# Compressing network's first layer with the key blocks as the stationary operand

## The chip, the cores and the metric

The kernel runs on one core of one Trainium2 chip. The metric is the device time of one execution in microseconds. Three executions of the kernel before took 3116.51, 3121.00 and 3122.85 us; the median is 3121.0 us.

## The reference, cut to what matters

The program is four transformer-like blocks one after the other, for one sequence of 512 tokens. The change lies in the last block, a sparse attention whose keys and values are first *compressed*: overlapping blocks of 32 tokens (a new one every 16 tokens, 31 blocks in all) are flattened and put through a small network of two layers, once for keys and once for values, for each of 2 groups. In outline:

```
blocks  = x[starts[:, None] + arange(32)] + position      # per group: 31 blocks of 32 tokens x 128 features
hidden  = silu(blocks.reshape(31, 32*128) @ w1 + b1)       # w1: 4096 x 256, one for keys, one for values
out     = hidden @ w2                                      # w2: 256 x 128
```

With 2 groups there are 62 blocks for keys and 62 for values. The first layer sums over 4096 numbers, that is 32 chunks of 128, one chunk for each token of a block. All of it is in float32.

## The kernel before, in words

Each engine has its own list of instructions, written out by hand; semaphores tie the lists together. No planner or scheduler reorders anything. Matrix products with the big weights are done in three passes over a float32 number split into a high and a low part (`product`, lines 486 to 491): ScalarE (ACT) makes the high part of a 128x1024 slab of weights (line 441), GpSimd (POOL) the low part (line 464), and TensorE (PE) runs the three products, with 512 columns moving. `SPLIT` is 3: three slabs are held in split form, so a slab is prepared while the ones before it are used.

The function `compress_and_project` (line 3270) interleaves two jobs. `project(u)`, for u from 0 to 15, projects queries and keys of the attention: 8 chunks of 3 products, 24 products with 512 moving columns. `compress(u)` does a sixteenth of the compressing network's first layer: 4 chunks (`li`) of 128 x 256 weights, steps 0 to 7 for the keys, 8 to 15 for the values. Before the change the weights are stationary, in two halves `m` of 128 columns, and the 62 block columns move (line 3339): 8 instructions in a step, each summing into its own PSUM bank `2 * kind + m`. VectorE (DVE) builds the 62 columns x 4 chunks that a step uses, from the keys or values plus a position (line 3312). The loop `project(u + 1)`, `compress(u)` runs to u = 13; then come `compress(14)`, the first half of `project(15)`, `compress(15)` and the second half of `project(15)`. The second layer follows (lines 3356 and 3360). So there are 16 compressing steps in 15 places: steps 13 and 14 touch.

On ScalarE each turn of its loop waits for `project(u)`, makes the high part of the slab three ahead, and copies the finished projection from PSUM (line 3420 or 3421). At u = 9 and at u = 15 it also applies Silu with the bias to the first layer's sums (line 3372), which lie with the 256 hidden units on the partitions, as the second layer wants them. SyncE's queue (SP) loads the weights of step u + 2 when step u is through.

Two other places of the program appear below because they show prices: `pool_mixer` (line 3027), products whose stationary operand changes between 128 and 64 rows and between 128 and 64 columns, and the per-head lift (line 2316), with 64 stationary columns.

Of the kernel before, what the change touches and what calls it, by code (L numbers as in the profile page):

```python
# [25 lines left out]
ACT = mybir.ActivationFunctionType  # L26

P = 128
# [3 lines left out]
KT = D // P  # L32
# [289 lines left out]
class Core:  # L322


    def __init__(self, nc, ctx, dram):
        self.nc, self.dram = nc, dram
        self.ctx = ctx
        sb = lambda n, s, dt=F32: ctx.enter_context(nc.sbuf_tensor(n, s, dt))
        self.ring = sb("ring", [P, RING, SLAB])
        self.w_hi = sb("w_hi", [P, SPLIT, SLAB], F32R)  # L330
        self.w_lo = sb("w_lo", [P, SPLIT, SLAB], F32R)
        self.h = sb("h", [P, KT, SEQ])
        self.x_hi = sb("x_hi", [P, KT, SEQ], F32R)
        self.x_lo = sb("x_lo", [P, KT, SEQ], F32R)
        self.r_hi = sb("r_hi", [P, 2, SEQ], F32R)
        self.r_lo = sb("r_lo", [P, 2, SEQ], F32R)
        self.inv = sb("inv", [P, SEQ])
        self.mem_hi = sb("mem_hi", [P, KT, NMEM], F32R)
        self.mem_lo = sb("mem_lo", [P, KT, NMEM], F32R)
        self.cst = sb("cst", [P, CONST_N])  # L340
        self.vec = sb("vec", [P, VEC_TOTAL])
        self.arena_n = (nc.sbuf_top - nc.sbuf_base) // 4 - 8
        self.arena = sb("arena", [P, self.arena_n])
        self.ps = ctx.enter_context(nc.psum_tensor("ps", [P, 8, SEQ], F32))
        names = ("product_done", "evacuated", "squares_done", "pairs_done", "sum_done", "root_done", "vec_chain",
                 "pool_chain", "act_step", "dve_step", "pe_step", "pe_step2", "pool_step", "dve_read", "scores_done",
                 "biased", "exp_done", "diag_done", "turned", "turned_copied", "out_done", "out_copied", "tmp_ready",
                 "high_done", "split_done", "raw_done", "hi_done", "lo_done", "x_ready", "h_written", "row_part",
                 "row_done", "row_read", "conv_gated", "conv_done", "conv_copied", "conv_squared", "conv_silu", "mix_done", "inverted", "cmp_copied", "cmp_cleared", "pool_copied", "row_high", "row_low", "cst_loaded", "vec_loaded", "bias_loaded", "feed_high", "feed_ready", "feed_squared", "feed_added",
                 "feed_summed", "feed_rooted", "feed_inverted", "gate_scaled", "up_scaled", "frev_negated", "frev_made", "frev_copied",  # L350
                 "lam_dots", "values_centred", "ret_squared", "ret_summed", "ret_rooted", "ret_normed", "closing_spread", "lam_sum", "lam_exp", "mem_squared", "mem_summed",
                 "mem_rooted", "mem_inverted", "mem_scaled", "mem_rounded", "mem_ready", "p_high", "p_low", "proj_done",
                 "proj_part", "proj_read", "rope_swapped", "rope_added", "roped", "factor_ready", "lifted", "lift_copied", "sub_squared", "sub_summed",
                 "sub_rooted", "sub_inverted", "sub_spread", "sub_made", "sub_applied")
        self.s = {n: Signal(ctx.enter_context(nc.semaphore(n))) for n in names}
        self.slab_loaded = [ctx.enter_context(nc.semaphore(f"slab_loaded{i}")) for i in range(RING)]
        self.x_loaded = [ctx.enter_context(nc.semaphore(f"x_loaded{i}")) for i in range(4)]
        self.aux = Signal(ctx.enter_context(nc.semaphore("aux_loaded")))
        self.stored = Signal(ctx.enter_context(nc.semaphore("stored")))
        self.cmp_loaded = [Signal(ctx.enter_context(nc.semaphore(f"cmp_loaded{i}"))) for i in range(2)]  # L360
        self.loaded = self.highs = self.lows = 0
        self.lows_taken = None
        self.slab_end = []
        self.early, self.early_after, self.late = [], [], []
        self.bank_read = [None] * 8
# [2904 lines left out]
def compress_and_project(k, kc, vc, kcmp, vcmp, spread, scr, w1, evacuate, after, second_loaded):  # L3270
# [6 lines left out]
    x = k.at(scr, 2, 4 * m2)  # L3277
    hid = k.at(scr + 512, 4, 64)
    w2 = k.at(scr + 768, 4, P)
    ready, part, hidden, second = s["dve_step"], s["pe_step"], s["act_step"], s["pe_step2"]  # L3280
    done, read, copied = s["product_done"], s["evacuated"], s["cmp_copied"]
    first, n = STREAM_AT["nsaqk"]
# [4 lines left out]
    with Stage(nc) as block:  # L3287
# [28 lines left out]
        @block.tensor  # L3316
        def _(pe):
            def project(u, c0=0, c1=KT):
                hi, lo = k.slab(pe, first + u, P)
                if c0 == 0:  # L3320
                    if u >= 4:
                        pe.wait_ge(read.handle, read.at(u - 3))
                    else:
                        k.bank(pe, 4 + u)
                for c in range(c0, c1):
                    ins = k.product(k.ps[:, 4 + u % 4, :], (hi[:, c, :], lo[:, c, :]),
                                    (k.x_hi[:, c, :], k.x_lo[:, c, :]), c == 0, c == KT - 1)
                if c1 == KT:
                    ins.then_inc(done.handle, 1)

            def compress(u):
                kind = u // 8
                pe.wait_ge(k.cmp_loaded[u % 2].handle, 16 * (u // 2 + 1))
                pe.wait_ge(ready.handle, ready.at(u + 1))
                for li in range(4):
                    for m in range(2):
                        if u % 8 == 0 and li == 0:
                            k.bank(pe, 2 * kind + m)
                        ins = nc.tensor.matmul(k.ps[:, 2 * kind + m, 0:m2], w1[u % 2][:, li, m * P:(m + 1) * P],  # L3339
                                               x[:, u % 2, li * m2:(li + 1) * m2], start=(u % 8 == 0 and li == 0),  # L3340
                                               stop=(u % 8 == 7 and li == 3))
                ins.then_inc(part.handle, 1)


            project(0)
            for u in range(n - 2):
                project(u + 1)
                compress(u)
            compress(n - 2)
            project(n - 1, 0, KT // 2)  # L3350
            compress(n - 1)
            project(n - 1, KT // 2, KT)
            pe.wait_ge(hidden.handle, hidden.at(4))
            pe.wait_ge(*second_loaded)
            for c in range(2):
                ins = nc.tensor.matmul(k.ps[:, 0, 0:m2], w2[:, c, :], hid[:, c, 0:m2], start=(c == 0), stop=(c == 1))
            ins.then_inc(second.handle, 1)
            for g in range(2):
                for c in range(2):
                    ins = nc.tensor.matmul(k.ps[0:NCMP, 1 + g, 0:P], hid[:, 2 + c, g * NCMP:(g + 1) * NCMP], w2[:, 2 + c, :],  # L3360
                                           start=(c == 0), stop=(c == 1))
                ins.then_inc(second.handle, 1)

        @block.scalar
        def _(act):
            for u in range(n):
                k.high(act, first + u + SPLIT)
                if u == 9 or u == n - 1:
                    kind = u // 10
                    act.wait_ge(part.handle, part.at(8 * kind + 8))  # L3370
                    for m in range(2 * kind, 2 * kind + 2):
                        nc.scalar.activation(hid[:, m, 0:m2], k.ps[:, m, 0:m2], ACT.Silu,
                                             bias=k.v("cmp_b1", m)).then_inc(hidden.handle, 1)
                act.wait_ge(done.handle, done.at(u + 1))
                k.high(act, first + u + 1 + SPLIT)
                evacuate(u, k.ps[:, 4 + u % 4, :]).then_inc(read.handle, 1)
            k.all_high(act)
            act.wait_ge(second.handle, second.at(1))
            nc.scalar.copy(kcmp[:, 0:m2], k.ps[:, 0, 0:m2]).then_inc(copied.handle, 1)
            act.wait_ge(cleared.handle, cleared.at(3))  # L3380
            for g in range(2):
                act.wait_ge(second.handle, second.at(2 + g))
                for h in range(2 * g, 2 * g + 2):
                    ins = nc.scalar.copy(vcmp[32 * h:32 * h + NCMP, :], k.ps[0:NCMP, 1 + g, 0:P])
                ins.then_inc(copied.handle, 1)
# [4 lines left out]
    for b in range(4):  # L3390
        k.bank_read[4 + b] = read.token(n - 3 + b)
    copied.advance(3)
    for g, v in ((ready, n), (part, n), (hidden, 4), (second, 3), (done, n), (read, n)):
        g.advance(v)


# [164 lines left out]
```

## Time and profile before

| | |
|---|---|
| median of three executions | 3121.0 us |
| the profiled execution | 3123.11 us, its span 3121.8 us |
| PE busy | 3020.9 us, 97% of the span |
| PE weight loads (PEld) busy | 2450.7 us, 79% |
| DVE, ACT, POOL busy | 41%, 38%, 35% |
| DMA queue's share of 16 engines | 27.9% |

A matmul's record spans its whole passage, so neighbouring records overlap; what a matmul costs in a stream is the distance from one start to the next. A float32 product that isn't split appears as two records of the same line (a pair of passes, each with its own weight load), so 128 instructions of line 3339 are 256 records. "128*62" in a row is rows by columns of the stationary operand, "128x512" what moves. A merged row covers many records: its first number is the start of the first one, the second the time from there to the end of the last.

### The profile page before, as it was taken

The page shows a single profiled execution, that of the slowest core. Times are in us where ns is not written, and L with a number is a line of the kernel's source. Part 1 is how long each engine was busy: PE and PEld are TensorE (multiplying, and loading weights), DVE is VectorE, ACT ScalarE, POOL GpSimd, SP SyncE. Part 2 cuts the span into 40 slices and gives each one's busy share as a digit, 9 for nine tenths or more (in the row PEclk, how much of TensorE's full clock was granted, in tenths as well). Part 3 has the DMA queues.
Part 4 walks back from the last instruction along what each step waited for, and adds up shares of the span by engine and source line. Part 5 has one row for each costly group of instructions (what it writes and reads, how often), then busy time and mean ns, then how long its engine had stood idle before and what let it go on. Part 6 is the DMA issues. An engine that isn't in the chain of part 4 may idle for free.

```text
span 3121.8 us, 35762 instructions
## 1 busy us (share of the span) xinstructions
PE 3020.9 (97%) x14184; PEld 2450.7 (79%) x14184; DVE 1288.3 (41%) x2303; ACT 1194.1 (38%) x2092; POOL 1106.5 (35%) x465
## 2 busy tenths in 40 slices
PE   8999999899999999999989999998999999999998
PEld 6888777678888878888758888887767878877787
DVE  5311288724121261121794232155734243347542
ACT  3322365743232342222423233245333343257522
POOL 4444432014444344444103444443423432320143
PEclk9999999999999999999999999999999999999999
DMA  4333332013332333333212333333322334410122
GB/s 149 95 95 95 96 109 87 1 35 101 101 95 95 92 98 95 94 101 95 91 54 95 101 95 100 96 95 93 124 61 80 96 116 144 143 48 1 35 95 75
DMA packets 78186, 278.25 MB, mean 89 GB/s; under 512 B 8599, under 2 KB 9495, under 8 KB 77636
## 3 DMA queue, kind: packets, MB, share of 16 engines
q1 hardware_dynamic: 78020, 275.96, 27.9%
q8 instruction: 113, 1.85, 0.2%
q14 instruction: 53, 0.43, 0.0%
HBM read 273.78 MB, written 6.08 MB: 90 GB/s over the span
## 4 chain that ended last, share of the span: by engine, by line
PE 86%; DVE 10%; ACT 2%; issue 1%; POOL 0%; DMA 0%; ACTq 0%; SPq 0%; DVEq 0%; POOLq 0%
PE ps L489 25%; PE ps L490 25%; PE ps L491 25%; DVE arena L2633 2%; PE ps L1759 1%; PE ps L1730 1%; DVE arena L2015 1%; PE ps L3339 1%; PE ps L1744 1%; PE ps L2683 1%; PE ps L2166 1%; PE ps L2180 1%; DVE w_lo L474 1%; PE ps L3132 1%; DVE arena L2099 1%
## 5 line engine op out<-in xcount | busy, mean ns | idle before, releaser
L464 POOL TENSOR_TENSOR w_lo<-ring,w_hi 128x1024 fp32r<-128x1024 f32 x449 | 1091.9, 2434 | 1884.5 <-ACT w_hi L441 1884.5
L489 PE MATMUL ps<-x_hi,w_hi 128*128 128x512 f32 x2168 | 857.7, 396 | 29.4 <-DVE x_lo L875 13.1
L491 PE MATMUL ps<-x_hi,w_lo 128*128 128x512 f32 x2168 | 847.6, 391 | 0.0
L490 PE MATMUL ps<-x_lo,w_hi 128*128 128x512 f32 x2168 | 847.3, 391 | 0.0
L441 ACT CAST w_hi<-ring 128x1024 fp32r<-128x1024 f32 x473 | 494.1, 1046 | 727.5 <-PE ps L491 721.9
L489 PEld LDWEIGHTS ps<-x_hi,w_hi 128*128 128x128 f32 x2168 | 409.2, 189 | 121.5 <-issue 21.7
L490 PEld LDWEIGHTS ps<-x_lo,w_hi 128*128 128x128 f32 x2168 | 409.5, 189 | 88.5 <-issue 4.1
L491 PEld LDWEIGHTS ps<-x_hi,w_lo 128*128 128x128 f32 x2168 | 409.1, 189 | 86.3
L489 PE MATMUL ps<-r_hi,w_hi 128*128 128x512 f32 x1120 | 436.4, 390 | 0.0
L490 PE MATMUL ps<-r_lo,w_hi 128*128 128x512 f32 x1120 | 435.9, 389 | 0.0
L491 PE MATMUL ps<-r_hi,w_lo 128*128 128x512 f32 x1120 | 435.7, 389 | 0.0
L1144 DVE TENSOR_TENSOR r_lo<-arena,r_hi 128x512 fp32r<-128x512 f32 x136 | 101.0, 747 | 575.4 <-ACT r_hi L1139 575.4
L1139 ACT CAST r_hi<-arena 128x512 fp32r<-128x512 f32 x136 | 83.8, 621 | 473.6 <-PE ps L491 473.6
L489 PEld LDWEIGHTS ps<-r_hi,w_hi 128*128 128x128 f32 x1120 | 210.4, 188 | 44.1 <-issue 0.2
L490 PEld LDWEIGHTS ps<-r_lo,w_hi 128*128 128x128 f32 x1120 | 210.4, 188 | 43.7
L491 PEld LDWEIGHTS ps<-r_hi,w_lo 128*128 128x128 f32 x1120 | 210.4, 188 | 43.6
L1402 DVE TENSOR_TENSOR arena<-ps,inv 128x512 f32<-128x512 f32 x88 | 60.9, 693 | 375.4 <-PE ps L491 375.4
L1374 ACT ACTIVATE arena<-arena 128x512 f32<-128x512 f32 x88 | 55.6, 632 | 407.5 <-DVE arena L1400 407.5
L1400 DVE TENSOR_TENSOR arena<-ps,inv 128x512 f32<-128x512 f32 x88 | 60.8, 691 | 284.5 <-PE ps L491 284.3
L3198 DVE TENSOR_TENSOR arena<-arena 128x512 f32<-128x512 f32 x32 | 74.0, 2314 | 98.4 <-ACT arena L1099 98.4
L489 PE MATMUL ps<-mem_hi,w_hi 128*128 128x512 f32 (+1 forms) x240 | 89.4, 372 | 5.7 <-POOL w_lo L464 5.6
L490 PE MATMUL ps<-mem_lo,w_hi 128*128 128x512 f32 (+1 forms) x240 | 88.4, 368 | 0.0
(302 smaller groups left out, 3283.5 us busy)
## 6 DMA issues: line engine op xcount, KB each, us to landing
ring<-in_stream SPq DMA_DIRECT2D x473, 512.0 KB, 3.5
arena<-in_cmp_w SPq DMA_DIRECT2D x16, 512.0 KB, 3.7
frev_copies<-frev SPq DMA_DIRECT2D x16, 240.0 KB
arena<-frev_copies SPq DMA_DIRECT2D x1, 3072.0 KB, 13.0
h<-in_x SPq DMA_DIRECT2D x4, 512.0 KB, 7.6
out<-arena SPq DMA_DIRECT2D x4, 512.0 KB
arena<-in_p SPq DMA_DIRECT2D x2, 512.0 KB
arena<-in_mem SPq DMA_DIRECT2D x1, 1024.0 KB
```

The source lines that it names most:

```text
L441: self.nc.scalar.copy(self.w_hi[:, n % SPLIT, :], self.ring[:, n % RING, :]).then_inc(self.s["high_done"].handle, 1)
L464: self.nc.gpsimd.tensor_tensor(self.w_lo[:, n % SPLIT, :], self.ring[:, n % RING, :], self.w_hi[:, n % SPLIT, :].bitcast(F32), ALU.subtrac ...
L489: nc.tensor.matmul(out, a[0], b[0], start=start, stop=False)
L490: nc.tensor.matmul(out, a[0], b[1], start=False, stop=False)
L491: return nc.tensor.matmul(out, a[1], b[0], start=False, stop=stop)
L1139: k.nc.scalar.copy(k.r_hi[0:w, i % 2, :], self.x[0:w, self.order[i], :]).then_inc(self.his.handle, 1)
L1144: k.nc.vector.tensor_tensor(k.r_lo[0:w, i % 2, :], self.x[0:w, self.order[i], :], k.r_hi[0:w, i % 2, :].bitcast(F32), ALU.subtract).then_i ...
L1374: nc.scalar.activation(hidden[:, f, :], hidden[:, f, :], ACT.Silu).then_inc(gate.handle, 1)
L1400: nc.vector.tensor_tensor(hidden[:, f, :], k.ps[:, base + 2 * (f % 3), :], inv, ALU.mult).then_inc(gate_scaled.handle, 1)
L1402: nc.vector.tensor_tensor(up[:, f % 2, :], k.ps[:, base + 2 * (f % 3) + 1, :], inv, ALU.mult).then_inc(up_scaled.handle, 1)
L2633: k.vlink(nc.vector.scalar_tensor_tensor(dst, src, tap_weight(c, tap), dst, ALU.mult, ALU.add))
L3198: lambda m, gate: nc.vector.tensor_tensor(y[0:heights[m], m, :], y[0:heights[m], m, :], gate, ALU.mult),
```

## The change

The operands of the first layer change places. The 62 block columns are now stationary, and all 256 columns of weights move: 4 instructions in a step instead of 8, into one PSUM bank `kind`, with the sum lying as 62 partitions x 256. Since the second layer wants the hidden units on the partitions, the sum of a kind is copied by ScalarE to SBUF (`flat`), turned by two TensorE transposes into bank `2 + kind`, and only then goes through Silu. For the keys the copy stands in ScalarE's turn 9, the transposes behind `compress(10)`, and Silu in turn 11. For the values the copy follows `compress(15)`, the transposes stand six products later, six products before the end of `project(15)`.

```diff
             def compress(u):
...
-                for li in range(4):
-                    for m in range(2):
-                        if u % 8 == 0 and li == 0:
-                            k.bank(pe, 2 * kind + m)
-                        ins = nc.tensor.matmul(k.ps[:, 2 * kind + m, 0:m2], w1[u % 2][:, li, m * P:(m + 1) * P],
-                                               x[:, u % 2, li * m2:(li + 1) * m2], start=(u % 8 == 0 and li == 0),
-                                               stop=(u % 8 == 7 and li == 3))
+                if u % 8 == 0:
+                    k.bank(pe, kind)
+                for li in range(4):
+                    ins = nc.tensor.matmul(k.ps[0:m2, kind, 0:256], x[:, u % 2, li * m2:(li + 1) * m2], w1[u % 2][:, li, :],
+                                           start=(u % 8 == 0 and li == 0), stop=(u % 8 == 7 and li == 3))
                 ins.then_inc(part.handle, 1)
+
+            def turn(kind):
+                pe.wait_ge(flat_copied.handle, flat_copied.at(kind + 1))
+                k.bank(pe, 2 + kind)
+                for m in range(2):
+                    ins = nc.tensor.transpose(k.ps[:, 2 + kind, m * 64:m * 64 + m2], flat[0:m2, kind, m * P:(m + 1) * P],
+                                              k.c("ident")[0:m2, 0:m2])
+                ins.then_inc(flat_turned.handle, 1)
...
             for u in range(n - 2):
                 project(u + 1)
                 compress(u)
+                if u == 10:
+                    turn(0)
             compress(n - 2)
             project(n - 1, 0, KT // 2)
             compress(n - 1)
-            project(n - 1, KT // 2, KT)
+            project(n - 1, KT // 2, KT - 2)
+            turn(1)
+            project(n - 1, KT - 2, KT)
             pe.wait_ge(hidden.handle, hidden.at(4))
...
                 if u == 9 or u == n - 1:
                     kind = u // 10
                     act.wait_ge(part.handle, part.at(8 * kind + 8))
-                    for m in range(2 * kind, 2 * kind + 2):
-                        nc.scalar.activation(hid[:, m, 0:m2], k.ps[:, m, 0:m2], ACT.Silu,
-                                             bias=k.v("cmp_b1", m)).then_inc(hidden.handle, 1)
+                    nc.scalar.copy(flat[0:m2, kind, :], k.ps[0:m2, kind, 0:256]).then_inc(flat_copied.handle, 1)
+                if u == 11 or u == n - 1:
+                    kind = u // 12
+                    act.wait_ge(flat_turned.handle, flat_turned.at(kind + 1))
+                    for m in range(2):
+                        nc.scalar.activation(hid[:, 2 * kind + m, 0:m2], k.ps[:, 2 + kind, m * 64:m * 64 + m2], ACT.Silu,
+                                             bias=k.v("cmp_b1", 2 * kind + m)).then_inc(hidden.handle, 1)
```

How the instructions stand on TensorE in the last stretch of the stage, before (line 3339 is the first layer, 489 to 491 the projection, 3356 and 3360 the second layer):

```order
L491 MATMUL ps<-x_hi,w_lo 128x512
L3339 MATMUL ps<-arena 128x62 x8
L489 MATMUL ps<-x_hi,w_hi 128x512
L490 MATMUL ps<-x_lo,w_hi 128x512
L491 MATMUL ps<-x_hi,w_lo 128x512
L489 MATMUL ps<-x_hi,w_hi 128x512
L490 MATMUL ps<-x_lo,w_hi 128x512
L491 MATMUL ps<-x_hi,w_lo 128x512
```

And the same place with the change (3340 is the first layer, 3348 the transposes):

```order
L491 MATMUL ps<-x_hi,w_lo 128x512
L3340 MATMUL ps<-arena 62x256 x4
L489 MATMUL ps<-x_hi,w_hi 128x512
L490 MATMUL ps<-x_lo,w_hi 128x512
L491 MATMUL ps<-x_hi,w_lo 128x512
L489 MATMUL ps<-x_hi,w_hi 128x512
L490 MATMUL ps<-x_lo,w_hi 128x512
L491 MATMUL ps<-x_hi,w_lo 128x512
L3348 MATMUL ps<-cst,arena 128x62 x2
L489 MATMUL ps<-x_hi,w_hi 128x512
L490 MATMUL ps<-x_lo,w_hi 128x512
L491 MATMUL ps<-x_hi,w_lo 128x512
```

Eight instructions with 62 moving columns have become four with 256, whose result is 62 partitions high; six products behind them two transposes have come in. In the other 14 places only the first of these two things has changed, but for the pair of transposes behind `compress(10)`.

ScalarE around its turns 9 to 11, before (441 is the high part of a slab, 3420 the copy of a projection, 3372 Silu):

```order
L3420 ACTIVATE arena<-ps 128x512
L3372 ACT_TABLE_LOAD
L3372 ACTIVATE arena<-ps,vec 128x62 [waits pe_step]
L3372 ACTIVATE arena<-ps,vec 128x62
L441 CAST w_hi<-ring 128x1024 [waits product_done,slab_loaded2]
L3420 ACTIVATE arena<-ps 128x512
L441 CAST w_hi<-ring 128x1024 [waits product_done,slab_loaded0]
L3420 ACTIVATE arena<-ps 128x512
```

And with the change (3436 is the copy of a projection, 3383 the new copy of the sum, 3388 Silu):

```order
L3436 ACTIVATE arena<-ps 128x512
L3383 COPY arena<-ps 62x256 [waits pe_step]
L441 CAST w_hi<-ring 128x1024 [waits product_done,slab_loaded2]
L3436 ACTIVATE arena<-ps 128x512
L441 CAST w_hi<-ring 128x1024 [waits product_done,slab_loaded0]
L3436 ACTIVATE arena<-ps 128x512
L3388 ACT_TABLE_LOAD
L3388 ACTIVATE arena<-ps,vec 128x62 [waits cmp_turned]
L3388 ACTIVATE arena<-ps,vec 128x62
L441 CAST w_hi<-ring 128x1024 [waits product_done,slab_loaded1]
```

The table load and Silu have moved two turns down, and Silu waits for the transposes there, ahead of the high part of a slab.

## Rows read from the trace of the kernel before

**Rows 1.** The page: busy time of the engines, and the last chain by engine and line.
```profile
PE 3020.9 (97%) x14184; PEld 2450.7 (79%) x14184; DVE 1288.3 (41%) x2303; ACT 1194.1 (38%) x2092; POOL 1106.5 (35%) x465
...
PE 86%; DVE 10%; ACT 2%; issue 1%; POOL 0%; DMA 0%; ACTq 0%; SPq 0%; DVEq 0%; POOLq 0%
```
**Rows 2.** Windows: the whole interleaved stage, busy time of each engine in it.
```profile
2618.12:2734.00 115.88, 115.36 (x644) 99.83 (x643) 36.62 (x64) 27.89 (x42) 37.74 (x17) 1.00 0.49 173
```
**Rows 3.** Timeline of PE around one step: start, length, engine, line, names, shapes, count.
```profile
2632.43 0.39 PE L490 MATMUL ps<-x_lo,w_hi 128*128 128x512 f32 x1
2632.66 0.40 PE L491 MATMUL ps<-x_hi,w_lo 128*128 128x512 f32 x1
2632.89 1.89 PE L3339 MATMUL ps<-arena 128*128 128x62 f32 x16
2634.59 0.48 PE L489 MATMUL ps<-x_hi,w_hi 128*128 128x512 f32 x1
2634.91 0.40 PE L490 MATMUL ps<-x_lo,w_hi 128*128 128x512 f32 x1
```
**Rows 4.** Timeline of PE at the doubled step.
```profile
2720.29 3.68 PE L3339 MATMUL ps<-arena 128*128 128x62 f32 x32
2723.78 0.48 PE L489 MATMUL ps<-x_hi,w_hi 128*128 128x512 f32 x1
2724.10 0.39 PE L490 MATMUL ps<-x_lo,w_hi 128*128 128x512 f32 x1
```
**Rows 5.** Timeline of PE where unsplit float32 products with 256 columns stream.
```profile
1624.35 1.89 PE L2675 MATMUL ps<-arena 128*128 128x256 f32 x8
1626.07 3.65 PE L2698 MATMUL ps<-arena,cst 128*128 128x512 f32 x8
...
1594.20 26.88 PE L2683 MATMUL ps<-arena 128*128 128x512 f32 x62 [1.71 <-ACT arena L2643]
```
**Rows 6.** Timeline of the weight loads in `pool_mixer`: two passes of 512 to a shape.
```profile
2259.70 0.29 PEld L3027 LDWEIGHTS ps<-arena 64*128 64x128 f32 x2 [0.76 <-issue]
2260.76 0.19 PEld L3027 LDWEIGHTS ps<-arena 128*64 128x64 f32 x2 [0.76 <-issue]
2261.76 0.20 PEld L3027 LDWEIGHTS ps<-arena 64*64 64x64 f32 x4 [0.81 <-issue]
2262.76 0.19 PEld L3027 LDWEIGHTS ps<-arena 128*64 128x64 f32 x2 [0.81 <-issue]
2263.77 0.29 PEld L3027 LDWEIGHTS ps<-arena 64*128 64x128 f32 x2 [0.81 <-DVE arena L2002]
2264.82 0.30 PEld L3027 LDWEIGHTS ps<-arena 128*128 128x128 f32 x2 [0.76 <-issue]
2265.36 0.19 PEld L3027 LDWEIGHTS ps<-arena 128*128 128x128 f32 x1 [0.24 <-issue]
```
**Rows 7.** Timeline of PE from 64 stationary columns back to 128.
```profile
663.95 1.09 PE L2316 MATMUL ps<-arena 128*64 128x128 f32 x16 [0.46 <-ACT arena L2264]
664.97 0.50 PE L489 MATMUL ps<-r_hi,w_hi 128*128 128x512 f32 x1
665.31 0.40 PE L490 MATMUL ps<-r_lo,w_hi 128*128 128x512 f32 x1
```
**Rows 8.** Timeline of PE: 128 stationary columns, then 31.
```profile
2731.20 0.56 PE L3356 MATMUL ps<-arena 128*128 128x62 f32 x4
2731.69 1.06 PE L3360 MATMUL ps<-arena 128*31 128x128 f32 x8
```
**Rows 9.** Timeline of PE: a pair of transposes (L1560) in a stream.
```profile
2165.39 0.44 PE L1560 MATMUL ps<-cst,arena 128*128 128x128 f32 x2
2165.66 0.61 PE L1574 MATMUL ps<-arena 128*128 128x128 f32 x4
```
**Rows 10.** Timeline of ACT: Silu in both places, and a copy of 274 columns.
```profile
2678.43 1.28 ACT L3372 ACT_TABLE_LOAD   x1
2679.72 0.52 ACT L3372 ACTIVATE arena<-ps,vec 128x62 f32<-128x62 f32 x2
...
2728.57 0.52 ACT L3372 ACTIVATE arena<-ps,vec 128x62 f32<-128x62 f32 x2 [6.47 <-PE ps L3339]
...
2743.64 0.89 ACT L3425 COPY arena<-ps 128x274 f32<-128x274 f32 x2
```
**Rows 11.** Timeline of POOL: low parts of two neighbouring slabs.
```profile
2699.84 2.40 POOL L464 TENSOR_TENSOR w_lo<-ring,w_hi 128x1024 fp32r<-128x1024 f32 x1 [4.88 <-ACT w_hi L441]
2707.12 2.40 POOL L464 TENSOR_TENSOR w_lo<-ring,w_hi 128x1024 fp32r<-128x1024 f32 x1 [4.88 <-ACT w_hi L441]
```

More of the change, by code:

```diff
@@ L348, in __init__ @@
                  "high_done", "split_done", "raw_done", "hi_done", "lo_done", "x_ready", "h_written", "row_part",
-                 "row_done", "row_read", "conv_gated", "conv_done", "conv_copied", "conv_squared", "conv_silu", "mix_done", "inverted", "cmp_copied", "cmp_cleared", "pool_copied", "row_high", "row_low", "cst_loaded", "vec_loaded", "bias_loaded", "feed_high", "feed_ready", "feed_squared", "feed_added",
+                 "row_done", "row_read", "conv_gated", "conv_done", "conv_copied", "conv_squared", "conv_silu", "mix_done", "inverted", "cmp_copied", "cmp_flat", "cmp_turned", "cmp_cleared", "pool_copied", "row_high", "row_low", "cst_loaded", "vec_loaded", "bias_loaded", "feed_high", "feed_ready", "feed_squared", "feed_added",
                  "feed_summed", "feed_rooted", "feed_inverted", "gate_scaled", "up_scaled", "frev_negated", "frev_made", "frev_copied",
@@ L3279, in compress_and_project @@
     w2 = k.at(scr + 768, 4, P)
+    flat = k.at(scr + 1280, 2, 256)
+    flat_copied, flat_turned = s["cmp_flat"], s["cmp_turned"]
     ready, part, hidden, second = s["dve_step"], s["pe_step"], s["act_step"], s["pe_step2"]
@@ L3392, in compress_and_project @@
     copied.advance(3)
-    for g, v in ((ready, n), (part, n), (hidden, 4), (second, 3), (done, n), (read, n)):
+    for g, v in ((flat_copied, 2), (flat_turned, 2), (ready, n), (part, n), (hidden, 4), (second, 3), (done, n), (read, n)):
         g.advance(v)
```

## The prediction, made before the changed kernel ran

> **What bounds the kernel now.** I read the page first: PE is busy for 97% of the span, no other engine for more than 41%, and the chain that ended last is 86% PE [rows 1]. Then the windows view, cut to the stage that the change touches: of its 115.88 us PE is busy for 115.36, at a granted clock of 1.00 (the upper of its two levels, 2.4 GHz), while DVE, ACT and POOL together have 102 us of work [rows 2]. So inside this stage a microsecond added to PE's stream is a microsecond added to the kernel, and the question is how long PE's stream becomes. For that I read PE's timeline by starts, not by busy time.
>
> Around one step [rows 3]: products of the projection follow each other every 0.23 us. The step's 16 passes begin at 2632.89, and the second product behind them begins at 2634.91. That is 2.02 us, of which one product is 0.23; a step costs 1.79 us. The passes are (1.89 - 0.28) / 15 = 0.108 us apart, with only 62 columns moving; I take that as the pace of loading 128 stationary columns, since two 128-column loads can't be nearer. 16 x 0.108 = 1.72; the other 0.07 is lost on the way back to the projection (its first two starts are 0.32 apart, not 0.23). Where steps 13 and 14 touch, 32 passes cost 3.49 + 0.32 - 0.23 = 3.58 us [rows 4], two steps.
>
> **Part 1: fewer, longer passes.** A step becomes 4 instructions, 8 passes, each with 256 columns moving. What such a pass costs stands in the trace: 8 passes with 256 columns of unsplit float32 take 1626.07 - 1624.35 = 1.72 us, 0.215 each, and 62 passes with 512 are (26.88 - 0.59) / 61 = 0.431 apart [rows 5]. So these passes cost about 0.84 ns a column, twice what the split products cost (0.23 us for 512). 8 x 0.215 = 1.72 us: just what the 16 short ones cost. Halving the instructions buys nothing, because moving columns have taken the place of weight loads, one for one.
>
> **Part 2: the stationary operand changes shape.** It was 128 x 128 throughout the stage; now it is 128 x 62 in a step and 128 x 128 in the projection, so the shape changes on the way in and on the way out. `pool_mixer` shows what that costs [rows 6]. Its pairs of 512-column passes should be 2 x 0.431 = 0.86 us apart. The weight loads are 1.00 us apart where the stationary operand has 64 columns (the four of 64 x 64 run in two halves at once), and 1.05 or 1.06 where it has 128. After a change of shape the next load does not start under the running pass: PEld is idle for 0.76 to 0.81 us ahead of it. Where the shape stays 128 x 128 the next load begins 0.54 us after the pair's first, under a pass. So going to a shape costs 0.14 us if it is 64 wide and 0.19 if it is 128 wide: a drain of about 0.09, and the load. Two other places agree. From 64 columns back to 128 [rows 7]: 16 passes in pairs of halves, 8 x 0.107, plus the load of 0.05 would put the second product of line 490 at 663.95 + 0.91 + 0.23 = 665.09; it starts at 665.31, 0.22 late. And into 31 columns [rows 8]: four passes of 0.108 begin at 2731.20, the next line starts at 2731.69, 0.06 late and its load still to come. That 62 columns count as another shape is my choice; 31 did, and 62 is not 128.
>
> The Trainium skill holds both views. Its page "TensorE: Matmul & The Clock Gate" (section Part 2, "Step-by-step") says that the queue pulls a weight load ahead of running matmuls, so that it is hidden; "TensorEngine Tiling (Array Packing)", section Key Properties, says that changing the tiling mode drains the engine. By the first rule part 2 costs nothing and the change comes out at the sum of rival A; by the second it costs what [rows 6] show, and the trace agrees with the second wherever the shape changes, with the first where it stays.
>
> So a place costs 1.72 + 0.14 + 0.19 = 2.05 us against 1.79: +0.26, in 15 places +3.9. In the doubled one the second step adds 1.72 against 1.79, -0.07. Bounds for a place: below, no cost of shape and no bubble, -0.07; above, 0.19 in and 0.22 + 0.02 out, +0.36. I take +0.26, since [rows 6] has five such changes with one answer.
>
> **Part 3: transposes.** Two pairs. A pair in a stream takes 0.27 us [rows 9], with 128 columns moving; here 62 move, but the stationary piece is 62 rows x 128, a third shape. Behind step 10 it adds the pair and one more change, 0.27 + 0.19 = 0.46; in the middle of the last projection the pair and two changes, 0.65. Sum +1.1 us, bounds 0.5 (no changes) to 1.2. I take 1.0, a little less than the sum for the shorter movement.
>
> **Part 4: ScalarE.** A copy of 62 x 256 is not in the trace; a copy of 274 columns takes 0.45 us [rows 10], so 0.4 each, on an engine idle for three quarters of the stage. At the end the chain is: step 15 ends, copy, transposes, Silu, second layer. Before, Silu began 0.23 us after PE went back to the projection (2728.57 against 2728.34) and took 0.52, with 2.9 us of projection over it. Now, counted from the step's end: copy done at 0.7; PE reaches the transposes after six products, at 1.6, so it doesn't wait (0.9 us in hand); transposes done near 2.3; Silu done near 2.9; PE reaches the second layer near 3.5. About 0.6 us is in hand; if both covers failed it would cost at most the chain's own 1.7 us.
>
> In turn 11 ScalarE now waits for the transposes behind step 10, that is 2.5 us after the projection it used to go on with, then does Silu for 0.5 (the table load of 1.28 us stands ahead of the wait and falls into it). Queued behind are the high part of a slab, and behind that POOL's low part, 2.40 us, and a copy out of PSUM. POOL is idle for 4.88 us of each turn [rows 11], and the slab made late is used two turns, over 14 us, later; the copied bank four turns later. SP's next slab load waits for POOL's low part, and its next load of first-layer weights stands behind that, but is itself not due before the following step ends, 7 us on. The delay of 3 us stays hidden: 0.
>
> **The sum.** 3.9 - 0.07 + 1.0 = +4.8 us. From the profiled execution, 3123.1, that is 3127.9; the profiled execution lies 2.1 us above the median of the three, so I forecast 3121.0 + 4.8 = 3125.8 us. That is 0.15% slower, and 0.2%, 6.2 us, is about what a measurement of this kernel can tell from no change.
>
> **The rivals.**
> A. The change of shape costs nothing: loads slip under running passes for 62 columns too, as they do for 128. Against it: five changes in [rows 6], one each in [rows 7, 8]; for it: none of those has 62 columns, and none goes from a split product into a narrow one. Then 16 x -0.07 + 0.54 = -0.6 us: 3120.4.
> B. Slower beyond doubt: in the 62-column shape each weight load is exposed, not the first of a step alone. Place: all 128 new passes. Price: a load of 62 columns, 62/128 x 0.108 = 0.05 us, x 128 = 6.7, on top of 4.8: 3132.5. It decides once 0.011 us a pass is exposed (that brings the sum over 6.2). For it: no row has more than two passes of one 64-wide operand in one half of the array. Against it: eight passes with 31 stationary columns are (1.06 - 0.27) / 7 = 0.113 us apart with 128 columns moving [rows 8], so 0.006 over the pace of [rows 5]. The upper bounds of parts 2 and 3 (+6.6) end on this side as well.
> C. Faster: a pass with 256 columns costs half of a 512-column split product, 0.23 / 2 = 0.115. Then a step is 0.92 + 0.33 = 1.25, saves 0.54, and 16 of them with 1.0 for the transposes give -7.6: 3113.4. Against it stand [rows 5], which are the same kind of product. The same page of the Trainium skill, section "Back-to-back issue gap", gives 262 cycles for 256 columns, near 0.11 us: this rule would lead here, and the trace has twice that for unsplit float32.
> D. The copy or Silu at the end comes late: up to +1.7 more, 3127.5.
>
> **How the numbers follow.** The forecast with its bounds: 0.70, of which 0.14 falls beyond 6.2 us (its upper bound is 6.6, and medians of three differ by a microsecond or two). A 0.12, all but 0.01 within 0.2%. B 0.09, slower. C 0.03, faster in 0.02. D 0.06, half of it slower. Together faster 0.03, same 0.71, slower 0.26. The range goes from A less one microsecond, 3119.5, to the forecast's upper bound, 3127.7, with two more for scatter, 3129.5; C, B and a little at the edges stay outside, under 2 in 10.
>
> **What will show it.** In PE's timeline: passes of line 3340 0.215 apart (parts 1, B, C); a place from its first pass to the second product behind it 2.2 to 2.3 us where it was 2.02, PEld idle ahead of the first 62-column load and ahead of the first 128-column load behind it (part 2, A); period of a turn 7.54 where it was 7.28 [rows 11]; no idle time on PE ahead of lines 3348 and 3368 (part 4, D). The forecast is wrong if a place costs under 1.9 us or over 2.2.

## The result and the profile after

The changed kernel took 3127.17 us (median of 21 runs, 3123.16 to 3128.02); the kernel before, measured with it, 3121.19 us (21 runs, 3116.51 to 3125.87). The ratio is 1.0015, 95% interval 1.0009 to 1.0021: slower by 2.8 to 6.6 us. I had forecast +4.8 us, 3125.8.

The stage itself can be read more sharply than the total. The page after has the same picture as before, PE at 97% [rows 1]:

```profile
span 3126.2 us, 35518 instructions
...
PE 3027.0 (97%) x14060; PEld 2438.7 (78%) x14060; DVE 1282.9 (41%) x2303; ACT 1194.1 (38%) x2094; POOL 1105.9 (35%) x465
...
PE 86%; DVE 10%; ACT 2%; issue 1%; POOL 0%; DMA 0%; ACTq 0%; SPq 0%; DVEq 0%; POOLq 0%
```

PE's records are 124 fewer and its weight loads 12 us less busy, and still the kernel is longer. Around one step PE's timeline after (columns as in [rows 3], which these answer) is:

```profile
2630.82 0.39 PE L491 MATMUL ps<-x_hi,w_lo 128*128 128x512 f32 x1
2631.14 1.94 PE L3340 MATMUL ps<-arena 128*62 128x256 f32 x8
2633.00 0.50 PE L489 MATMUL ps<-x_hi,w_hi 128*128 128x512 f32 x1
2633.34 0.39 PE L490 MATMUL ps<-x_lo,w_hi 128*128 128x512 f32 x1
```

and the weight loads at the same place:

```profile
2630.59 0.19 PEld L491 LDWEIGHTS ps<-x_hi,w_lo 128*128 128x128 f32 x1
2631.13 1.48 PEld L3340 LDWEIGHTS ps<-arena 128*62 128x62 f32 x8 [0.35 <-issue]
2633.00 0.19 PEld L489 LDWEIGHTS ps<-x_hi,w_hi 128*128 128x128 f32 x1 [0.39 <-issue]
```

The last product ahead of the step starts at 2630.82, the step at 2631.14: 0.32 us later, not 0.23. The step's first load starts with it, where every load of the projection starts 0.22 us ahead of its product. Eight passes are (1.94 - 0.38) / 7 = 0.22 us apart. On the way back the load is idle for 0.39 us again. From the last product before to the second one behind: 2633.34 - 2630.82 = 2.52 us; before, 2634.91 - 2632.66 = 2.25 [rows 3]. That is +0.27 us a place. The first passes of two neighbouring steps are 7.54 us apart in the changed kernel, as forecast.

ScalarE at the end of the stage, and POOL where Silu of the keys holds it up (these answer to [rows 10, 11]):

```profile
2730.41 0.37 ACT L3383 COPY arena<-ps 62x256 f32<-62x256 f32 x1 [6.81 <-PE ps L3340]
2732.26 0.52 ACT L3388 ACTIVATE arena<-ps,vec 128x62 f32<-128x62 f32 x2 [1.49 <-PE ps L3348]
```
```profile
2702.77 2.40 POOL L464 TENSOR_TENSOR w_lo<-ring,w_hi 128x1024 fp32r<-128x1024 f32 x1 [7.62 <-ACT w_hi L441]
2708.11 2.39 POOL L464 TENSOR_TENSOR w_lo<-ring,w_hi 128x1024 fp32r<-128x1024 f32 x1 [2.95 <-ACT w_hi L441]
```

The copy is done at 2730.78 and PE turns at 2731.89; Silu ends at 2732.78 and PE comes to the second layer at 2733.65. POOL got one slab 2.5 us late (in the turns before it its idle time is 5.15 us here, 4.88 before), and the next on time. PE shows no idle time in the whole stage:

```profile
2731.57 0.40 PE L491 MATMUL ps<-x_hi,w_lo 128*128 128x512 f32 x1
2731.89 0.33 PE L3348 MATMUL ps<-cst,arena 62*128 62x62 f32 x2
2732.16 0.50 PE L489 MATMUL ps<-x_hi,w_hi 128*128 128x512 f32 x1
2732.49 0.40 PE L490 MATMUL ps<-x_lo,w_hi 128*128 128x512 f32 x1
...
2733.41 0.39 PE L491 MATMUL ps<-x_hi,w_lo 128*128 128x512 f32 x1
2733.65 0.55 PE L3368 MATMUL ps<-arena 128*128 128x62 f32 x4
```

Below, "the stage" is the time from the first product of `project(0)` to the first record of the second layer, from the starts in PE's timeline. Its first products, before and after, are:

```profile
2614.72 0.39 PE L489 MATMUL ps<-x_hi,w_hi 128*128 128x512 f32 x1
```
```profile
2612.62 0.39 PE L489 MATMUL ps<-x_hi,w_hi 128*128 128x512 f32 x1
```

It ends at 2731.20 before [rows 8] and at 2733.65 after: 116.48 and 121.02 us, +4.54. It is 121.02 in a second trace of the changed kernel too. (The window of [rows 2] begins 3.4 us later than the stage and ends 2.8 us behind it; the 0.52 us in which PE is idle there lie behind the second layer.)

The two spans differ by 4.4 us as well, but only by chance is that the same number: the changed kernel's trace came to the stage 2.1 us earlier (its first step stands at 2623.59, before at 2625.61) and lost 2.0 us behind it. What it lost there lies in two places where the granted clock is at its lower level, 1.2 GHz. Two windows of the trace after (busy us of PE, PEld, DVE, ACT, POOL, then the clock), behind the stage:

```profile
2763.70:2767.00 3.30, 3.30 (x5) 1.01 (x4) 2.47 (x16) 2.11 (x11) 0.39 (x1) 0.50 0.49 155
2760.00:2763.60 3.60, 1.68 (x12) 1.28 (x11) 1.53 (x1) 3.32 (x9) 2.60 (x2) 1.00 0.40 140
```

and the same stretch before, with no such drop:

```profile
2760.00:2765.00 5.00, 3.38 (x13) 1.60 (x12) 4.69 (x20) 3.44 (x12) 1.66 (x1) 1.00 0.56 188
```

PE had been idle for 1.92 us ahead of it in both traces (it waits for ScalarE at the start of the attention). From the second layer to a product of line 1741 behind these windows the changed kernel takes 34.31 us and the one before 33.80, 0.5 less. The 40 tiny products near the end, before and after, are the other place, with 1.5 us:

```profile
3106.04 4.63 PE L693 MATMUL ps<-cst,arena 128*128 128x1 f32 x40
```
```profile
3108.99 6.14 PE L693 MATMUL ps<-cst,arena 128*128 128x1 f32 x40
```

The second trace of the changed kernel shows that this scatter can be larger: its span is 3121.9 us, 4.4 less than the first one's, with the same stage, which it reaches 4.6 us earlier. So a total of one run carries several microseconds that have nothing to do with the stage, and I compare stages.

### The profile page after: what moved, and what is told of

It reads as the page before. It is cut to its first block, busy times and chain, and to the rows that moved or that the text cites. A ratio compares the mean times of both kernels' runs of the same rounds, so it can differ in the third digit from the quotient of the medians.

```text
span 3126.2 us, 35518 instructions
## 1 busy us (share of the span) xinstructions
PE 3027.0 (97%) x14060; PEld 2438.7 (78%) x14060; DVE 1282.9 (41%) x2303; ACT 1194.1 (38%) x2094; POOL 1105.9 (35%) x465
## 4 chain that ended last, share of the span: by engine, by line
PE 86%; DVE 10%; ACT 2%; issue 1%; POOL 0%; DMA 0%; ACTq 0%; SPq 0%; DVEq 0%; POOLq 0%
PE ps L489 25%; PE ps L490 25%; PE ps L491 25%; DVE arena L2633 2%; PE ps L1759 1%; PE ps L1730 1%; DVE arena L2015 1%; PE ps L3340 1%; PE ps L1744 1%; PE ps L2683 1%; PE ps L2166 1%; PE ps L2180 1%; DVE w_lo L474 1%; PE ps L3132 1%; DVE arena L2099 1%
## 5 line engine op out<-in xcount | busy, mean ns | idle before, releaser
L491 PE MATMUL ps<-mem_hi,w_lo 128*128 128x512 f32 (+1 forms) x240 | 88.2, 367 | 0.0
```

Source lines behind the costliest of these rows:

```text
L491: return nc.tensor.matmul(out, a[1], b[0], start=False, stop=stop)
```

## The experiments

Theory 1: a change of the stationary operand's width drains the array and leaves the next weight load uncovered, at every entry and exit. Rival: the wide passes or the new orientation cost the time. All totals are medians, each with its ratio to the kernel before on the same chip; "first to second" is from a place's first pass to the second product behind it.

**The changed kernel again (after_again).** No edit.

> The changed kernel once more, on the same chip as the three variants beside it. In the first pair of traces the time from the first compressing step to the second layer grew from 105.6 to 110.0 us (+4.4), in steps of 0.26 us a place; the rest of the difference of the spans lay in other stages. Theory 1 (a change of the stationary operand's width drains the array) and every rival expect the same here: +4.4 us in the stage, first pass to second product behind it 2.27 to 2.28 us, total 3 to 6 us over the kernel before.

Measured: 3126.95 us, ratio 1.0017 (1.0008 to 1.0026); stage 121.02; first to second 2.20 or 2.21 us. The expectation's 2.28 counted the drain ahead of the first pass in; it stands ahead of the recorded start (0.32 instead of 0.23), and 2.21 + 0.09 = 2.30. The +4.5 us belong to the stage.

**66 columns instead of 62 (pad66).**

```diff
-    ins = nc.tensor.matmul(k.ps[0:m2, kind, 0:256], x[:, u % 2, li * m2:(li + 1) * m2], w1[u % 2][:, li, :],
+    ins = nc.tensor.matmul(k.ps[0:66, kind, 0:256], x[:, u % 2, li * m2:li * m2 + 66], w1[u % 2][:, li, :],
```

The blocks' buffer also gets a cleared tail, into which the last slice reaches, and the buffer `hid` behind it moves to another address.

> The stationary slices are 66 columns wide instead of 62 (the four extra columns are the next chunk's; their four result rows are not used). Nothing else differs. Theory 1a: any width other than that of the neighbouring products drains the array; then a place costs what it costs with 62 (first pass to second product 2.28 us, stage +4.4, total about 3125.5). Theory 1b: only a change between the array's tilings (up to 32, up to 64, up to 128 columns) drains it; 66 counts as 128, the first load slips under the last product, and first pass to second product is 8 x 0.215 + 0.23 = 1.95 us against 2.02 before; with transposes that still change shape (+1.0) the stage is 0 us from before, total about 3121. Rival (the wide passes themselves, or reading the blocks as stationary operand, cost the time): as 1a, but pad128 then is slow too.

Measured: 3121.12 us, ratio 0.9996 (0.9987 to 1.0004); stage 116.26, that is 4.8 us less for four more columns. PE and its loads around a step (compare the two fences of the changed kernel above):

```profile
2630.83 0.39 PE L491 MATMUL ps<-x_hi,w_lo 128*128 128x512 f32 x1
2631.06 1.89 PE L3341 MATMUL ps<-arena 128*66 128x256 f32 x8
2632.60 0.58 PE L489 MATMUL ps<-x_hi,w_hi 128*128 128x512 f32 x1
2633.02 0.39 PE L490 MATMUL ps<-x_lo,w_hi 128*128 128x512 f32 x1
```
```profile
2630.84 1.66 PEld L3341 LDWEIGHTS ps<-arena 128*66 128x66 f32 x8
2632.57 0.19 PEld L489 LDWEIGHTS ps<-x_hi,w_hi 128*128 128x128 f32 x1
2632.79 0.19 PEld L490 LDWEIGHTS ps<-x_lo,w_hi 128*128 128x128 f32 x1
```

The step starts 0.23 us behind the last product, first to second is 1.96, and the view marks no idle time ahead of any load. The passes are as wide and the orientation is the changed kernel's, so the rival falls, and so does "any change of width" (1a). The array takes 66 columns like 128, and 62 not.

**128 columns, transposes too (pad128).**

```diff
-    ins = nc.tensor.matmul(k.ps[0:m2, kind, 0:256], x[:, u % 2, li * m2:(li + 1) * m2], w1[u % 2][:, li, :],
+    ins = nc.tensor.matmul(k.ps[:, kind, 0:256], x[:, u % 2, li * m2:li * m2 + 128], w1[u % 2][:, li, :],
-    nc.tensor.transpose(k.ps[:, 2 + kind, m * 64:m * 64 + m2], flat[0:m2, kind, m * P:(m + 1) * P], k.c("ident")[0:m2, 0:m2])
+    nc.tensor.transpose(k.ps[:, 2 + kind, m * P:(m + 1) * P], flat[:, kind, m * P:(m + 1) * P], k.c("ident"))
```

> The stationary slices are 128 columns wide (overlapping the next chunks; the 66 extra result rows are not used), the copy takes all 128 partitions, and the transposes are 128 x 128. No operand's shape changes in the stage. Theories 1a and 1b: first pass to second product 1.95 us (2.02 before, 2.28 with 62 columns), PEld not idle ahead of the first load of a step; two pairs of transposes add 0.5; stage -0.5 us against before, -4.9 against the change; total about 3120.7. Rival (wide passes or the new orientation cost the time, not the shape): first pass to second product stays at 2.28, stage +4, total about 3125.5.

Measured: stage 115.97, 0.51 less than before, as expected; first to second 1.96, the same as with 66 columns: a load of 66 and one of 128 are equally hidden under passes of 0.215. The total is 3123.49 us, ratio 1.0002 (0.9993 to 1.0011), above the 3120.7 I had written; a stage half a microsecond shorter does not show through the scatter of its totals, 3119.51 to 3124.21. The trace taken of it has a span of 3118.3. Its transposes in the last projection:

```profile
2724.81 0.39 PE L491 MATMUL ps<-x_hi,w_lo 128*128 128x512 f32 x1
2725.04 0.38 PE L3349 MATMUL ps<-cst,arena 128*128 128x128 f32 x2
2725.18 0.48 PE L489 MATMUL ps<-x_hi,w_hi 128*128 128x512 f32 x1
2725.49 0.40 PE L490 MATMUL ps<-x_lo,w_hi 128*128 128x512 f32 x1
```

They add 2725.49 - 2724.81 - 2 x 0.23 = 0.22 us there, and 7.42 - 7.22 = 0.20 behind step 10 (from the first pass of one step to that of the next).

**Two halves of the array (halves).**

```diff
+    twice = k.at(scr + 1792, m2)                  # ident[:, 0:62] + ident[:, 64:126], made by DVE
+    lo = 64 * (li % 2)
-    ins = nc.tensor.matmul(k.ps[0:m2, kind, 0:256], x[:, u % 2, li * m2:(li + 1) * m2], w1[u % 2][:, li, :],
-                           start=(u % 8 == 0 and li == 0), stop=(u % 8 == 7 and li == 3))
+    ins = nc.tensor.matmul(k.ps[lo:lo + m2, kind, 0:256], x[:, u % 2, li * m2:(li + 1) * m2], w1[u % 2][:, li, :],
+                           start=(u % 8 == 0 and li < 2), stop=(u % 8 == 7 and li >= 2))
-    nc.tensor.transpose(k.ps[:, 2 + kind, m * 64:m * 64 + m2], flat[0:m2, kind, m * P:(m + 1) * P], k.c("ident")[0:m2, 0:m2])
+    nc.tensor.matmul(k.ps[:, 2 + kind, m * 64:m * 64 + m2], flat[:, kind, m * P:(m + 1) * P], twice, start=True, stop=True)
```

> Uses the 62-column shape: even chunks sum into partitions 0 to 61, odd chunks into 64 to 125 of the same bank, so that two stationary operands lie in the two halves of the array. Both halves are copied (two copies), and one product with two stacked identities turns and adds them (unsplit float32, two passes, stationary 128 x 128, no change of shape). Theory 1: the two halves run together as they do in the per-head lift (rows 7: 16 passes in 8 slots), a step is 0.14 + 4 x 0.215 + 0.19 = 1.19 us against 1.79 before and 2.05 with the change; 15 places x -0.60, a further -0.93 for the doubled step, +1.0 for the turning products: stage -8.9 us against before, total about 3112, faster than both. Rival: passes with 256 float32 columns in the two halves run one after the other (they share the moving side): a step stays at 2.05, total about 3126.

Measured: 3114.37 us, ratio 0.9977 (0.9967 to 0.9986); stage 107.58, -8.90 against before, as expected. The total is 7.2 us less than before, 2.4 above the 3112 expected. Around a step:

```profile
2630.99 0.39 PE L491 MATMUL ps<-x_hi,w_lo 128*128 128x512 f32 x1
2631.30 1.08 PE L3344 MATMUL ps<-arena 128*62 128x256 f32 x8
2632.32 0.50 PE L489 MATMUL ps<-x_hi,w_hi 128*128 128x512 f32 x1
2632.65 0.39 PE L490 MATMUL ps<-x_lo,w_hi 128*128 128x512 f32 x1
```
```profile
2631.30 0.63 PEld L3344 LDWEIGHTS ps<-arena 128*62 128x62 f32 x8 [0.35 <-issue]
2632.32 0.19 PEld L489 LDWEIGHTS ps<-x_hi,w_hi 128*128 128x128 f32 x1 [0.39 <-issue]
```

From the first of the eight passes to the next product it is now 2632.32 - 2631.30 = 1.02 us where it was 1.86, 0.84 less, while the idle times of 0.35 and 0.39 us ahead of the loads are the same. The halves run together. The price of the shape is still paid, but now it buys something.

**More places (split_before, split_after).** The same cut in both kernels (`l0`, `l1` bound the loop over `li`):

```diff
-                project(u + 1)
-                compress(u)
+                project(u + 1, 0, KT // 2)
+                compress(u, 0, 2)
+                project(u + 1, KT // 2, KT)
+                compress(u, 2, 4)
```

> The kernel before, with steps 0 to 13 cut in two: the first two chunks in the middle of the projection ahead, the other two behind it. 14 places more, the work the same, stationary operands 128 wide throughout. Theory 1b (only a change between the array's tilings drains): each more place costs the way back that the trace of before shows, 0.07 us: stage 105.6 + 1.0 = 106.6 us, total about +1. Rival (any break between unsplit and split products costs 0.3 us, of whatever width): stage 105.6 + 4 = 110.

> The same cut in the changed kernel: 14 places more with 62 stationary columns. Theory 1b: each costs a drain and a load in (0.14) and a drain and a load out (0.19 to 0.21), 0.34: stage 110.05 + 4.8 = 114.8 us, total about 3131.5. Rival B of the prediction (what is lost is lost in every pass, not at the change of shape): stage stays 110.

Measured: before, cut: 3125.06 us, ratio 1.0007 (0.9998 to 1.0016), stage 117.95 (+1.47). Changed, cut: 3131.89, ratio 1.0031 (1.0019 to 1.0042), stage 127.16 (+6.14). (The 106.6 and 114.8 us of the expectations count from the first compressing pass to the second layer, 105.6 and 110.05 us in the kernels uncut; counted as the stage is here they are 117.5 and 125.8.) In both, the first step now comes before its weights, and PE waits once (the kernel before, cut, and then the changed one, cut):

```profile
2620.25 0.39 PE L491 MATMUL ps<-x_hi,w_lo 128*128 128x512 f32 x1
2621.08 1.10 PE L3339 MATMUL ps<-arena 128*128 128x62 f32 x8 [0.44 <-DMA arena<-in_cmp_w]
```
```profile
2620.28 0.39 PE L491 MATMUL ps<-x_hi,w_lo 128*128 128x512 f32 x1
2621.26 1.08 PE L3340 MATMUL ps<-arena 128*62 128x256 f32 x4 [0.59 <-DMA arena<-in_cmp_w]
```

Counted by starts, that wait is 0.98 - 0.32 = 0.66 us in the changed kernel and 0.83 - 0.23 = 0.60 in the other. Without it 14 more places cost 0.9 us with 128 stationary columns, 0.06 each, and 5.5 us with 62, 0.39 each, against 0.07 and 0.34 expected. The cost goes with the number of changes of shape. More places without such a change cost next to nothing, so the rival of split_before falls. Rival B of the prediction, which puts it into the passes, would have left the changed kernel's stage where it was.

**Fewer places (pairs_after).** Two projections, then two steps:

```diff
-            for u in range(n - 2):
+            for u in range(0, n - 2, 2):
                 project(u + 1)
+                project(u + 2)
                 compress(u)
-                if u == 10:
+                compress(u + 1)
+                if u == 8:
                     turn(0)
-            compress(n - 2)
             project(n - 1, 0, KT // 2)
+            compress(n - 2)
             compress(n - 1)
```

> The changed kernel with the steps in pairs: two projections, then two steps; 8 places instead of 15, the transposes of the keys behind step 9. Theory 1b: 7 x 0.34 = 2.4 us less: stage 107.7, still slower than before (105.6) by 2 us. Rival B: stage stays 110.

Measured: 3126.10 us, ratio 1.0015 (1.0005 to 1.0024); stage 119.89, only 1.13 less than the changed kernel. (The 107.7 us expected are 118.7 as the stage is counted here.) The first seven pairs have 3.93 or 3.94 us from first to second, but for the one that the transposes follow; the last has 2730.44 - 2725.04 = 5.40, because step 15 waits for its weights, which can be loaded only when step 13 is through:

```profile
2725.04 1.48 PEld L3340 LDWEIGHTS ps<-arena 128*62 128x62 f32 x8 [0.35 <-issue]
2728.23 1.48 PEld L3340 LDWEIGHTS ps<-arena 128*62 128x62 f32 x8 [1.71 <-DMA arena<-in_cmp_w]
```
```profile
2730.44 0.40 PE L490 MATMUL ps<-x_lo,w_hi 128*128 128x512 f32 x1
```

The wait is 5.40 - 3.93 = 1.47 us. 1.13 + 1.47 = 2.6 us for 7 places, 0.37 each: the mechanism holds, and a new wait took back over half of it.

**Halves in pairs (halves_pairs).** The edits of both.

> The two-halves kernel (stage 96.6 us) with the steps in pairs as well. Theory 1b: 7 places fewer at 0.34, stage 94.2 us, 11.4 less than before; total about 3112, or 9 to 12 us under the kernel before. Rival: the steps' operands (loads of weights, VectorE's columns) now come late in a pair, PE idles ahead of the second step, and the stage stays at 96 to 97.

Measured: 3115.41 us (3108.62 to 3116.17), ratio 0.9970 (0.9960 to 0.9981), stage 108.59, one more than without pairs. (Expected were 94.2 us of stage, 105.2 as it is counted here, and a total 9 to 12 us under the kernel before; it is 6.3 under.) The rival was right for the last pair:

```profile
2713.74 1.08 PE L3344 MATMUL ps<-arena 128*62 128x256 f32 x8
2716.79 1.08 PE L3344 MATMUL ps<-arena 128*62 128x256 f32 x8 [1.98 <-DMA arena<-in_cmp_w]
```

and the wait brought another loss. In the windows of this trace around it the granted clock goes down behind the wait:

```profile
2713.00:2716.80 3.80, 1.82 (x13) 0.82 (x12) 0.78 (x5) 0.00 (x0) 0.00 (x0) 1.00 1.01 368
2716.80:2721.50 4.70, 4.70 (x19) 3.57 (x20) 0.00 (x0) 0.90 (x3) 0.00 (x0) 0.64 0.35 138
```

The two losses account for the stage, by an estimate from these rows: 107.58 - 7 x 0.39 = 104.9 us without them; steps 14 and 15 start 3.05 us apart instead of 0.86 (four slots of 0.215), 2.2 more; and 0.36 of the clock over 4.70 us is 1.7. The sum is 108.8, measured 108.59.

**Halves, pairs only where nothing is late (halves_ahead, halves_again).**

```diff
-            for u in range(n - 2):
-                project(u + 1)
-                compress(u)
-                if u == 10:
-                    turn(0)
+            project(1)
+            compress(0)
+            for u in range(1, 12, 2):
+                project(u + 1)
+                project(u + 2)
+                compress(u)
+                compress(u + 1)
+                if u == 9:
+                    turn(0)
+            project(n - 2)
+            compress(n - 3)
             compress(n - 2)
```

> The two-halves kernel with steps 1 to 12 in pairs (step 0 alone, then two projections and two steps, six times), and the tail as in the kernels before: steps 13 and 14 together, step 15 in the middle of the last projection. 9 places instead of 15. In the last runs a place less was worth 0.37 us, and pairs in the tail made step 15 wait for its weights. Theory: no wait left, 6 x 0.37 = 2.2 us off the two-halves kernel's 107.6 us (counted from the stage's first product): 105.4, against 116.5 before; total 10 to 11 us under the kernel before, about 3111. Rival: a transfer or VectorE's columns are late in one of the middle pairs too, PE idles there, and the stage stays at 107 to 109.

> The two-halves kernel once more beside it on the same chip: stage 107.6 us from its first product, total 6 to 9 us under the kernel before.

Measured: halves_ahead 3112.30 us, ratio 0.9967 (0.9955 to 0.9979), stage 105.22; halves_again 3114.69, ratio 0.9975 (0.9964 to 0.9986), stage 107.58. Six places less brought 2.36 us, 0.39 each, and PE has no idle time in the stage, so the rival falls. This kernel has the shortest stage, 11.3 us less than before. Its total is 8.9 us less, where I had expected 10 to 11, and by the totals it can't be told from halves_again: their intervals overlap.

| kernel | places | stationary columns | stage us | ratio to before |
|---|---|---|---|---|
| before | 15 | 128 | 116.48 | 1 |
| changed | 15 | 62 | 121.02 | 1.0015 |
| pad66 | 15 | 66 | 116.26 | 0.9996 |
| pad128 | 15 | 128 | 115.97 | 1.0002 |
| split_before | 29 | 128 | 117.95 | 1.0007 |
| split_after | 29 | 62 | 127.16 | 1.0031 |
| pairs_after | 8 | 62 | 119.89 | 1.0015 |
| halves | 15 | 62, two at once | 107.58 | 0.9977 |
| halves_pairs | 8 | 62, two at once | 108.59 | 0.9970 |
| halves_ahead | 9 | 62, two at once | 105.22 | 0.9967 |

## Why the prediction was right, point by point

**Part 1 held.** 128 passes with 256 columns cost what 256 with 62 did: pad66 and pad128 have just these passes and no idle weight load around a step, and their stages are 0.2 and 0.5 us shorter than before. Rival C, half the price a pass, falls with them and with the 0.22 us read in the changed kernel.

**Part 2 held, and my choice in it.** Taken was +0.26 us a place; measured +0.27 by the starts, and 0.26 by the steady growth of the difference between the two traces from place to place. That 62 columns count as another shape than 128, which I had chosen rather than read, is shown by pad66, which differs in little else. Of the two rules of the Trainium skill the runs bear out the one of "TensorEngine Tiling (Array Packing)", section Key Properties, that changing the tiling mode drains the engine. The same page of the Trainium skill lists, under Available Configurations, tiles of 32, 64 and 128 columns. The trace agrees with that border: 62 columns pay (pad66 against the changed kernel), 64 pay on the way back [rows 7], 66 don't. Rival A falls. In the doubled place the second step brought no more than the first one's change: +0.21 us there by the trace.

**Part 3: the term that was mis-sized.** I took 1.0 us for the two pairs of transposes. Behind step 10 the difference between the traces grows by 0.53 us where a place alone gives 0.26: 0.27. In the last projection 2732.49 - 2731.57 = 0.92 us less two products is 0.46. Sum 0.73. These 0.3 us are the distance between +4.8 and +4.54. Two things were too dear, and pad128 separates them. There the transposes change no shape, and the two pairs cost 0.22 and 0.20 us: 0.2 a pair, not 0.27. The 0.27 of [rows 9] already had an uncovered weight load in it:

```profile
2165.39 0.20 PEld L1560 LDWEIGHTS ps<-cst,arena 128*128 128x128 f32 x2 [0.34 <-DVE arena L1609]
```

And the three changes of shape cost 0.73 - 0.42 = 0.31 us together, if a pair costs the same in both kernels, where I had 3 x 0.19 = 0.57. That only 62 columns move instead of 128 does not make the pair itself cheaper: its two starts are 0.11 us apart in both (0.33 - 0.22 and 0.38 - 0.27, the length of the merged row less that of its last record). Why a change of shape is cheaper around transposes than in [rows 6], no run shows.

**Part 4 held.** No idle time on PE ahead of the transposes or of the second layer, with 1.1 and 0.9 us in hand where I had 0.9 and 0.6. The late Silu of the keys delayed POOL by 2.5 us, the very time forecast for ScalarE, and that was used up by its idle time. Rival D falls.

**Rival B** falls with the two cut kernels, whose added places add no pass, and with the 0.22 us a pass in the changed kernel. Pad66 alone would not decide it: it leaves the narrow shape altogether.

**The total** was forecast at +4.8 and came out at +6.0 in medians, +4.7 by the ratio of 1.0015, with 2.8 to 6.6 in the interval. The stage explains 4.5; what lies between that and 6.0 I put down to where the clock goes down in a run. Of the 21 runs of the changed kernel the two with a mean granted clock of 0.991 took 3123.16 and 3123.27 us, the others, at 0.989 or 0.990, 3126.53 to 3128.02. But no run was made to separate the clock from the change, so this stays argued. There was luck in the total too: the forecast stood on a median of three runs that lay between 3116.51 and 3122.85 us, and that median, 3121.0, happened to be that of 21 runs to 0.2 us.

## What to carry to other kernels

The float32 products that aren't split paid for moving columns what the weight loads had cost: 8 passes with 256 columns at 0.215 us against 16 with 62 at 0.108. Exchanging the operands to halve the number of weight loads gains nothing once the moving side is as long as the loads were. A stationary operand of 62 columns between full-width ones cost about 0.33 us for each round trip (from the last product before to the second behind, 2.52 us against 2.19 with 66), with one step in it or two. Three things helped: widening it past 64 with columns that nobody reads, staying in the narrow shape longer, and using the other half of the array at the same time. When steps are put closer together, check first what each of them waits for: the weights' two buffers allowed pairs in the middle of the stage and not at its end.

## What the runs showed of the hardware that I had not expected

- Four more stationary columns (66 for 62) made the stage 4.8 us shorter, though more is loaded and more is computed.
- Passes over 256 float32 columns in the two halves of the array run together, as those over 128 do [rows 7]: from the first of eight to the next product it is 1.02 us, against 1.86 in one half.
- A wait of 2.0 us on PE was followed by a mean granted clock of 0.64 over 4.7 us (halves_pairs), a loss on top of the wait.
- Two traces of the same kernel, the changed one, differ by 4.4 us in span and not at all in the stage.
